# Gathering the tokens of two experts with one 256-column matrix, in a decoder step with routed experts

**Profiler page.** How to read it: one execution, slowest core, us unless ns; L and a number is a source line. 1 busy time by engine, 2 the same in 40 slices (tenths; PEclk the granted TensorE clock), 3 DMA queues, 4 the chain that set the end, 5 groups by cost and what they waited for, 6 DMA issues and landing times.

```text
span 1978.8 us, 25968 instructions
## 1 busy us (share of the span) xinstructions
PE 1811.6 (92%) x9820; PEld 1536.2 (78%) x9820; DVE 1471.0 (74%) x1660; ACT 1103.8 (56%) x1071; POOL 125.7 (6%) x118
## 2 busy tenths in 40 slices
PE   5998989999974389879999999999999999999996
PEld 5988559999974286567888888888888888888884
DVE  5566756664689967456879878879788798787886
ACT  3543344443565353436757757657667577576674
POOL 0000100000166301000000000000000000000000
PEclk9999799999997688879989999999999999899998
DMA  8744724555531347327979979979899799699892
GB/s 258 232 155 156 279 98 155 186 174 190 192 103 64 127 151 252 122 96 250 372 276 341 377 259 370 372 245 371 291 337 370 268 360 374 244 372 344 284 375 108
DMA packets 282727, 492.12 MB, mean 249 GB/s; under 512 B 7712, under 2 KB 99872, under 8 KB 282634
## 3 DMA queue, kind: packets, MB, share of 16 engines
q1 hardware_dynamic: 271946, 449.59, 65.1%
q0 software_dynamic: 10704, 41.48, 5.8%
HBM read 485.57 MB, written 6.41 MB: 249 GB/s over the span
## 4 chain that ended last, share of the span: by engine, by line
PE 81%; DVE 11%; ACT 3%; DMA 2%; issue 2%; SPq 0%; DVEq 0%; ACTq 0%
PE bank L873 15%; PE bank L875 15%; PE bank L874 15%; PE bank L545 7%; PE bank L546 7%; PE bank L547 7%; DVE cv L1608 4%; PE bank L807 4%; PE bank L567 2%; PE bank L559 2%; DVE wlo L1273 2%; PE bank L673 1%; PE bank L698 1%; DMA raw<-in_w_xk 1%; DMA kv<-in_cache_mem_v 1%
## 5 line engine op out<-in xcount | busy, mean ns | idle before, releaser
L1722 DVE TENSOR_TENSOR wlo<-raw,whi 128x2048 fp32r<-128x2048 f32 x333 | 762.0, 2289 | 148.4 <-ACT whi L1200 148.0
L1200 ACT ACTIVATE whi<-raw 128x2048 fp32r<-128x2048 f32 x333 | 638.3, 1917 | 256.6 <-PE bank L875 256.6
L873 PE MATMUL bank<-whi,xeh 128*128 128x512 f32 x896 | 357.9, 399 | 1.5 <-DVE xel L1736 1.5
L875 PE MATMUL bank<-whi,xel 128*128 128x512 f32 x896 | 352.9, 394 | 0.0
L874 PE MATMUL bank<-wlo,xeh 128*128 128x512 f32 x896 | 350.4, 391 | 0.0
L545 PE MATMUL bank<-xh,whi 128*128 128x264 f32 (+1 forms) x1056 | 307.3, 291 | 22.1 <-DVE xl L1344 8.6
L1273 DVE TENSOR_TENSOR wlo<-raw,whi 128x2048 fp32r<-128x2048 f32 (+1 forms) x93 | 210.9, 2268 | 148.1 <-ACT whi L927 147.7
L546 PE MATMUL bank<-xl,whi 128*128 128x264 f32 (+1 forms) x1056 | 303.5, 287 | 0.0
L547 PE MATMUL bank<-xh,wlo 128*128 128x264 f32 (+1 forms) x1056 | 303.3, 287 | 0.0
L927 ACT ACTIVATE whi<-raw 128x2048 fp32r<-128x2048 f32 (+1 forms) x93 | 175.6, 1889 | 167.4 <-PE bank L547 153.7
L545 PEld LDWEIGHTS bank<-xh,whi 128*128 128x128 f32 x1056 | 203.1, 192 | 24.2 <-issue 16.9
(11 more groups left out here) (297 smaller groups left out, 2216.0 us busy)
## 6 DMA issues: line engine op xcount, KB each, us to landing
raw<-in_moe_w_gate SPq DMA_DIRECT2D x112, 1024.0 KB, 5.2
raw<-in_moe_w_up SPq DMA_DIRECT2D x112, 1024.0 KB, 5.3
raw<-in_moe_w_down SPq DMA_DIRECT2D x112, 1024.0 KB, 5.2
kv<-in_cache_mem_k POOLq DMA_DIRECT2D x16, 1024.0 KB, 6.9
raw<-in_b_w_pw SPq DMA_DIRECT2D x12, 1024.0 KB, 5.4
raw<-in_ffn_w_gate SPq DMA_DIRECT2D x11, 1024.0 KB, 5.4
raw<-in_ffn_w_up SPq DMA_DIRECT2D x11, 1024.0 KB, 5.4
raw<-in_w_xk SPq DMA_DIRECT2D x8, 1024.0 KB, 10.9
```

The source lines that it names most:

```text
L873: pe.matmul(y[:, :], x_hi, w_hi, start=first, stop=False)
L875: mm = pe.matmul(y[:, :], x_lo, w_hi, start=False, stop=last)
L1200: act.activation(whi[:, p % SPLIT, :], raw[:, p % RAW, :], ACT.Copy).then_inc(hi_done, 1)
L1722: dve.tensor_tensor(wlo[:, p % SPLIT, :], raw[:, p % RAW, :], whi[:, p % SPLIT, :].bitcast(F32), ALU.subtract).then_inc(lo_done, 1)
```

**Timings so far.**

| what | value |
|---|---|
| median of 3 runs | 1975.32 us (1974.51 to 1975.48) |
| span of the profiled execution | 1978.8 us |
| PE busy | 1811.6 us (92%) |
| PEld busy | 1536.2 us (78%) |
| DVE busy | 1471.0 us (74%) |
| ACT busy | 1103.8 us (56%) |
| mean granted TensorE clock | 0.931 |
| DMA moved | 492.12 MB, 249 GB/s over the span |

**Computes.**

```
def moe_swiglu(h, w_router, w_gate, w_up, w_down):
    logits = h @ w_router
    top_v, top_i = lax.top_k(logits, 2)
    gates = sum over the two of one_hot(top_i, 8) * softmax(top_v)
    for e in range(8):
        out = out + gates[..., e:e + 1] * swiglu(h, w_gate[e], w_up[e], w_down[e])
```

**Change tried.** The loop of experts becomes a loop of pairs. `gather` runs once for a pair: `sr` has 256 columns, 128 for each expert of the pair, and the product goes to four banks (G[1], U[1], XB, G[0]) of 2 slices by 256 columns. It has again 48 matmuls, now of 256 columns. The third token tile, of 8 rows, is padded with zeros to 128 rows, so that all 48 have 128 rows. `xeh` and `xel` hold both experts' tokens, in the place of buffers that are free by then; ACT and DVE copy four banks per pair, where they copied two per expert. It is placed where the gather was, in the second expert of a pair (and once ahead of expert 0); in the first expert of a pair nothing stands there. `sf` is built for each expert (three instructions), `sr` once for a pair (six), in block c = 3 of the second expert. The pairs 0 to 2 are a loop on PE, ACT and DVE, with two experts in its body; pair 3 stands behind it. A memset of the third token tile is new, ahead of the last dense product.

```
-        def gather(ready):
+        def gather(pair_no):
-            pe.wait_ge(s_built, ready)
-            for dst, k0 in ((XB, 0), (G[1], 4)):
-                for kk in range(4):
-                    for tt, n_rows in TT:
+            pe.wait_ge(sr_built, pair_no)
+            for j, dst in enumerate((G[1], U[1], XB, G[0])):
+                for kk in range(2):
+                    k = 2 * j + kk
+                    for tt in range(3):
                         for part in (hth, htl):
-                            mm = pe.matmul(dst[:, kk * CAP:(kk + 1) * CAP], part[0:n_rows, tt, (k0 + kk) * P:(k0 + kk + 1) * P],
-                                           sr[0:n_rows, tt, :], start=(tt == 0 and kk == 0 and part is hth),
+                            mm = pe.matmul(dst[:, kk * 2 * CAP:(kk + 1) * 2 * CAP], part[:, tt, k * P:(k + 1) * P], sr[:, tt, :],
+                                           start=(tt == 0 and kk == 0 and part is hth),
                                            stop=(tt == 2 and part is htl), skip_group_check=True)
...
             if p == NE - 2:
                 transposes(ps, e, CH - 1)
-                if not last:
+                if next_pair is not None:
                     pe.wait_ge(prep_done, 8 * ps + e + 1)
-                    gather(8 * ps + e + 2)
+                    gather(next_pair)
...
-            with pe.Fori(0, EXPERTS - 1) as e:
-                expert(ps, e)
-            expert(ps, EXPERTS - 1, last=True)
+            with pe.Fori(0, EXPERTS // 2 - 1) as q:
+                expert(ps, q, 0)
+                expert(ps, q, 1)
+            expert(ps, EXPERTS // 2 - 1, 0)
+            expert(ps, EXPERTS // 2 - 1, 1, last=True)
...
+        own(dve.memset(ytok[:, 2, :], 0.0))
         pieces("o1", 4, add_residual)
...
+        def build_sf(column):
+            for tt in range(3):
+                ins = dve.tensor_scalar(sf[:, tt, :], iota[:, :], rt[:, 2, tt, bass.ds(column, 1)],
+                                        rt[:, 0, tt, bass.ds(column, 1)], ALU.is_equal, ALU.mult)
+            ins.then_inc(sf_built, 1)
+        def build_sr(column):
+            for tt in range(3):
+                for slot in range(2):
+                    ins = dve.tensor_scalar(sr[:, tt, slot * CAP:(slot + 1) * CAP], iota[:, :],
+                                            rt[:, 2, tt, bass.ds(column + slot, 1)], rt[:, 0, tt, bass.ds(column + slot, 1)],
+                                            ALU.is_equal, ALU.mult)
+            ins.then_inc(sr_built, 1)
...
             if kind == "g" and half == 0 and c == 3 and not last:
                 dve.wait_ge(prep_ready, 8 * ps + e + 1)
-                build_s(e + 1)
+                build_sf(e + 1)
+                if next_pair is not None:
+                    build_sr(e + 1)
```

More of the change, by code:

```diff
@@ L831, in transposes, with piece @@
             mm.then_inc(t_ready, 1)
-        def piece(ps, e, p, opens_pass=False, last=False):
+        def piece(ps, e, p, slot, tokens=None, opens_pass=False, next_pair=None):
             kind, c, half = EP[p]
@@ L870, in piece @@
                 else:
-                    x_hi, x_lo = xeh[:, 4 * half + k, :], xel[:, 4 * half + k, :]
+                    rows_of = slice(slot * CAP, (slot + 1) * CAP)
+                    x_hi, x_lo = xeh[:, 4 * half + k, rows_of], xel[:, 4 * half + k, rows_of]
                     first, last = half == 0 and k == 0, half == 1 and k == 3
@@ L876, in piece, with expert @@
             mm.then_inc(piece_done, 1)
-        def expert(ps, e, last=False):
+        def expert(ps, q, slot, last=False):
+            e = 2 * q + slot
+            pair_no = 4 * ps + q + 2 if slot == 1 and not last else None
             for p in range(2, NE):
-                piece(ps, e, p, last=last)
+                piece(ps, e, p, slot, next_pair=pair_no)
             if not last:
-                piece(ps, e + 1, 0)
-                piece(ps, e + 1, 1)
+                piece(ps, e + 1, 0, 1 - slot, tokens=pair_no)
+                piece(ps, e + 1, 1, 1 - slot)
             pe.wait_ge(oel_done, 16 * ps + 2 * e + 2)
@@ L1200, in split_moe, with tokens_hi @@
             act.activation(whi[:, p % SPLIT, :], raw[:, p % RAW, :], ACT.Copy).then_inc(hi_done, 1)
[L1202 to L1205, removed]
+        def tokens_hi(pair_no):
+            for j, src in enumerate((G[1], U[1], XB, G[0])):
+                act.wait_ge(gat_ready, 4 * pair_no - 3 + j)
+                act.activation(xeh[:, 2 * j:2 * j + 2, :], src[:, :].rearrange("p (k r) -> p k r", k=2), ACT.Copy)\
                     .then_inc(xeh_done, 1)
@@ L1210, in h_hi, with piece @@
             act.activation(hTh[:, :], TB[:, :], ACT.Copy).then_inc(hTh_done, 1)
-        def piece(ps, e, p, last=False):
+        def piece(ps, e, p, next_pair=None, last=False):
             kind, c, half = EP[p]
@@ L1220, in piece, with expert @@
                 h_hi(56 * ps + 7 * e + CH)
-                if not last:
-                    tokens_hi(16 * ps + 2 * e + 3)
+                if next_pair is not None:
+                    tokens_hi(next_pair)
             if not last or p + SPLIT < NE:
                 split_moe(ps, e, p + SPLIT)
-        def expert(ps, e, last=False):
+        def expert(ps, q, slot, last=False):
+            e = 2 * q + slot
+            pair_no = 4 * ps + q + 2 if slot == 1 and not last else None
             for p in range(2, NE):
-                piece(ps, e, p, last)
+                piece(ps, e, p, pair_no, last)
             act.wait_ge(prep_done, 8 * ps + e + 1)
@@ L1241, in run_pass @@
                     split_moe(ps, 0, p)
-            tokens_hi(16 * ps + 1)
+            tokens_hi(4 * ps + 1)
             piece(ps, 0, 0)
             piece(ps, 0, 1)
-            with act.Fori(0, EXPERTS - 1) as e:
-                expert(ps, e)
-            expert(ps, EXPERTS - 1, last=True)
+            with act.Fori(0, EXPERTS // 2 - 1) as q:
+                expert(ps, q, 0)
+                expert(ps, q, 1)
+            expert(ps, EXPERTS // 2 - 1, 0)
+            expert(ps, EXPERTS // 2 - 1, 1, last=True)
         run_pass(0)
@@ L1301, in add_residual @@
             if n == ND - 1:
+                own.settle()
                 for tt, n_rows in enumerate(ROWS):
@@ L1688, in _ @@
         dve.sem_inc(mask_done, 1)
-        for tt, n_rows in enumerate(ROWS):
+        for tt in range(3):
             dve.wait_ge(hth_done, tt + 1)
-            own(dve.tensor_tensor(htl[0:n_rows, tt, :], hnf[0:n_rows, tt, :], hth[0:n_rows, tt, :].bitcast(F32), ALU.subtract))
+            own(dve.tensor_tensor(htl[:, tt, :], hnf[:, tt, :], hth[:, tt, :].bitcast(F32), ALU.subtract))
         dve.wait_ge(gate_exp, 1)
```

79 lines of the change are left out of this document (41 added, 38 removed).

**Forecast.** The prediction took PE's own work to bound the kernel (81% of the chain of what ended last). Its gains and losses summed to 36.1 us, taking the 1975.3 us median to 1939.2, range 1925 to 1953.

**Effect.** The edit saved 1.6% of the run time.

The changed kernel took 1945.29 us (median of 4 runs, 1940.85 to 1949.43) beside 1975.40 us for the kernel before (4 runs, 1974.51 to 1983.57): a ratio of 0.9841, 95% interval 0.9818 to 0.9864. The forecast was 1939.2 us in a range of 1925 to 1953. The profiled execution took 1943.53 us, with a span of 1941.6 us.

The account below looks back on a forecast made before the run.

Parts of the forecast that it names:

- Four gathers gone, a wait of 4.6 us in their place: Experts 1, 3, 5, 7: 37.57 us of gathers go, PE waits 4.6 us for hTl at each boundary; 19.2 us gained.
- Clock there: Behind those four boundaries: 6.9 us of old half-clock loss gained, 8.0 lost after the new waits; net -1.1 us.
- Three gathers at 0.12 apart: Gathers of experts 2, 4, 6: 48 256-column matmuls at full clock, 5.76 us each; 10.2 us gained.
- the tails: Half clock behind the three kept gathers goes, 1.7 us a time; 5.2 us gained.
- First gather: Gather ahead of expert 0: clock rises after 5.0 us, 7.9 us long, 5.5 gained; 2.0 more behind it.
- Builds: DVE's nine builds, not six, in block c = 3 make PE 0.3 us late three times; 0.9 us lost.
- Turns: Loop turns: two branches back fetch instructions for the two-expert body, 2 us each; 4.0 us lost, bounds 0 and 10.2.
- (a): Loop turn is free, body still held or fetch runs ahead: 1935.2 us, chance 0.12.
- (b): Clock holds over the 4.6 us wait at boundaries without gather: 8 us better, 1931.2 us, chance 0.04.
- (c): 256 columns buy nothing, the gather runs at half clock, 10.1 us: 1961.6 us, chance 0.10.
- (d): Loop turn stalls two engines one behind the other, 15.7 us for 4.0: 1950.9 us, chance 0.08.
- (e): Slower, weight transfers can't come faster, rings held to 320 GB/s: 2000 us, chance 0.04.

Follow-up runs that it names:

- h_first: Changed kernel with the copies hTh and hTl ahead of the next weights' split on ACT and DVE at boundaries without gather; 1927.4 us, ratio 0.9743.
- fill_wait: Changed kernel with 36 extra 256-column matmuls, result unread, on PE behind the transposes at the boundaries without gather; 1936.5 us, ratio 0.9790.
- short_fill: Changed kernel with hTh and hTl ahead of the split, pair loop written out, and 16 unread matmuls in each of four waits; 1917.8 us, ratio 0.9700.
- pair_body: Kernel before, gathers kept, with only the loop body on PE, ACT and DVE made two experts long; 1985.3 us, ratio 1.0046.
- unrolled: Changed kernel with the loop over pairs written out on PE, ACT and DVE in the first pass; 1932.3 us, ratio 0.9774.
- after_again: The changed kernel run once more, unaltered, in a later session; 1948.7 us, ratio 0.9844 to the kernel before.
- pad_only: Kernel before with only the third token tile padded to 128 rows, 128 columns and a gather for each expert; 1931.4 us, ratio 0.9768.
- wide_unpadded: Changed kernel with the gather's matmuls reading 8 rows of the third tile again; 1964.6 us, ratio 0.9920.
- grouped_rows: Kernel before with the gather's tile loop outside its slices, so 3 changes of height per gather and not 15; 1953.4 us, ratio 0.9879.
- h_first_unrolled: Changed kernel with hTh and hTl ahead of the split and the first pass's pair loop written out; 1922.8 us, ratio 0.9728.

**Why the prediction was right, and what its account missed.**

Term by term, predicted and then measured in the profile after:

- **Four gathers gone, a wait of 4.6 us in their place (+19.2).** Idle times of 4.58, 4.58, 4.58 and 4.64 us, 18.4 in all: +19.2. h_first shows that the wait is the order on ACT and DVE, as said.
- **Clock there (-1.1).** Behind the four waits PEclk over 6 us is 0.76 to 0.65 (0.72 and 0.65 between the rows shown): 14.6 us at half clock, 6.6 lost, against the 6.9 of the prediction gained: +0.3. fill_wait and short_fill show that the idle time is what lets it fall.
- **Three gathers at 0.12 apart (+10.2).** 5.76, 5.75 and 5.76 us, and full clock behind them: +10.2, and +5.2 for the tails.
- **First gather (+5.5, +2.0).** 8.64 us, not 7.9: the clock rose after 6 us, not 5. +4.75; the tail +2.0.
- **Builds (-0.9).** PE started 0.43 us late in each of three (0.56 and 0.33 us between starts, for twice 0.23): -1.3.
- **Turns (-4.0, bounds 0 to 10.2).** 2.83 and 3.12 us idle; counted like the builds, 3.22 and then 0.33 us, and 3.51 and then 0.34, for twice 0.23: -6.5. The branch took 5.5 to 5.8 us and 12 scatter matmuls hid 2.8 of it. This term was sized too small, because I gave much weight to the 3.93 us of a branch beside silent rings. pair_body and unrolled show the mechanism from both sides. Half clock behind a turn, as in pair_body and after_again, was not in the sum.

They sum to 33.9 us of 36.1; the stretch fell by 34.0. The span fell by 37.2, since the part ahead of the experts happened to be 3.1 us shorter. The medians moved by only 30.1: the profiled execution of before lay above its median and that of after below. But the timed gain was 30 to 31 us in both sessions, so chance alone is a weak account of the 6 us by which the forecast was too low. 2.2 us of them are in the terms above, and about 3 us are half clock that some executions have and the sum did not (after_again). The rest can't be told from the play of up to 12 us in the part ahead.

What was missed is which part earns the gain. The prediction read the spacing of 0.12 us for the wide gather from 256-column streams and named the changes of height in half a sentence. It did not cost them, so it did not ask what the padding does with 128 columns. The timeline of before held the answer; these rows of the gather at 1145.7, not shown ahead, are at full clock:

```profile
1145.95 0.28 PE L807 MATMUL bank<-sr,hth 128*128 128x128 f32 x1
1146.06 0.28 PE L807 MATMUL bank<-sr,htl 128*128 128x128 f32 x1
1146.27 0.32 PE L807 MATMUL bank<-sr,hth 8*128 8x128 f32 x1
1146.43 0.27 PE L807 MATMUL bank<-sr,htl 8*128 8x128 f32 x1
1146.63 0.33 PE L807 MATMUL bank<-sr,hth 128*128 128x128 f32 x1
1146.80 0.27 PE L807 MATMUL bank<-sr,htl 128*128 128x128 f32 x1
```

A slice of six takes 0.96 us (1145.95 to 1146.91 by the rows that follow), where six at 0.11 take 0.67. Eight slices: 2.3 us of the 3.9 by which the gather was too long, start to start. The rest, and 1.7 us behind each, was the clock. The seven later gathers give 28.5 us in pad_only, the clock behind them about 12, and the first gather 2.9: nearly all of its 44.5.

The account by parts, in stretches: padding alone -44.5 us; width and pairing without padding -10.9; both -34.0 and -31.3. So on top of the padding, pairing costs 10.5 to 13.3 us; the intervals of the ratios (0.9750 to 0.9786, and from 0.9809 up for the changed kernel) bear this out. A pair's periods say where: 256.9 us in pad_only, 262.1 and 262.8 after. The wide gather is 0.45 us longer (5.84 for 5.39, start to start); at the boundary without gather the time from the transposes to the next product is 0.56 us shorter (1000.19 to 1005.37, and 1133.35 to 1139.09 in pad_only); the turn adds 2.99 or 3.28 from start to start; the rest, 2.3 to 2.7 us, is half clock behind the wait (3.4 and 4.2 us of it, so 1.5 and 1.9 lost) and the 0.43 us behind nine builds. One thing the width does earn: the padded first gather reaches full clock within it at 256 columns (8.64 us), and at 128 columns it does not (876.88 to 887.38 us in pad_only, 10.5 us). Pairing by itself is not bad: with wait and turn repaired, a pair takes 255.0 us in short_fill, 2.0 less than in pad_only.

The rivals: the turn was not free (a), the clock did not hold over the wait (b), the wide gather did run at full clock (c), a turn did not stall two engines one behind the other, since the 6.2 us between DVE's branch at 1151.16 and its sequencer's next instruction lay in its slack (d), and PE waited for no transfer (e): 387 GB/s were carried in the gather's window.

What stays open: what exactly makes the clock fall in a gather with 8-row or 64-row matmuls. At 128 columns it fell with 15 changes in every later gather, and with 3 in or behind six of seven, at 64 rows and at 8, and in no later gather at 120 or 128; in wide_unpadded it held through all three later gathers, with 15 changes each. So the changes alone don't decide it. No run here tells the short matmuls themselves from the time lost at the changes. Nor was a height between 64 and 120 rows tried.

**What to carry to other kernels.**

When a change has two parts, cost each as if it came alone: here the cheap part (a last tile padded to full height) was worth more than the whole, and the costly part only paid once what it uncovered was repaired. Before work is taken from the busiest engine, list what stood in its shadow, and reorder that first. When a loop's body doubles, look in the trace for queues of kind instruction during the loop, and for the branch's length.

**What the runs showed of the hardware.**

- A change between matmuls of 128 and of 8 rows costs 0.13 to 0.15 us at 128 columns (grouped_rows, before) and about 0.19 at 256 (wide_unpadded); 64 rows cost as 8 do, 120 rows nothing.
- An idle time of 4.6 us on PE was followed by half clock in all 16 places of four kernels (2.9 to 6.0 us of it), one of 1.84 to 1.90 us in two of four places (h_first) and three of four (h_first_unrolled), and a turn's 2.6 to 3.1 us in 6 of 12.
- PE's branch back took 5.4 to 5.8 us, with weights in flight, where the body had two experts, and at most 0.23 us where it had one; the branch behind the last expert took 3.93 us with none in flight. That the weights make the difference between 3.93 and 5.4 wasn't tested.
- From one execution to the next the same instructions ahead of the experts ended up to 12 us apart, with PE at half clock for more or less of them.
